# First norm, recurrent stage and one attention gate tile reordered in a hybrid decoder layer

## The edit

Three parts. In the first norm, the sink rows and the constants are loaded earlier in the queue; a small `memset` on GpSimd that reads block 1 (then block 3) stands ahead of the load of the value weights (then of all later weight loads); the exponentials of the sink rows and the tables from `lam` move to the end of the stage; and the loop is taken apart, so that block bi's transposes and moves are issued with the scaling of block bi+2, the statistics of bi+3 and the root of bi+3 between them. VectorE now moves out group 0 of each block and ScalarE groups 1 to 3. In the attention stage, gate tile 15 is no longer made beside the third group of heads, but at the head of the fourth group's stretch, ahead of the tiles 0 to 3 that were made there before; the rates of the interleaving follow. In the recurrent stage, the four exponentials of a round are issued one at a time behind later gate groups, and the second scan of a round moves behind the convolution and the first `gr` tile.

```diff
--- before.py
+++ after.py
@@ -473,12 +473,13 @@
         act(rs, var, AF.Sqrt, bias=eps_t[0:rs.ap[0][1], :])
         recip(rs, rs)
 
-    def norm_stats(x, n, slot, st):
+    def norm_stats(x, n, slot, st, root=True):
         for j in range(4):
             P.op("dve", lambda e, j=j: e.bn_stats(out=st[0:n, j, :], in_=x[0:n, j * 512:(j + 1) * 512]), [x[0:n, j * 512:(j + 1) * 512]], [st[0:n, j, :]])
         mvv = mv_all[0:n, slot, :]
         P.op("dve", lambda e: e.bn_aggr(out=mvv, in_=st[0:n].rearrange("p a b -> p (a b)")), [st[0:n]], [mvv])
-        sums_to_rstd(mv_all[0:n, slot, 0:1], mv_all[0:n, slot, 1:2], rs_all[0:n, slot:slot + 1])
+        if root:
+            sums_to_rstd(mv_all[0:n, slot, 0:1], mv_all[0:n, slot, 1:2], rs_all[0:n, slot:slot + 1])
 
     def norm_h(x, n, slot, g, b, dst):
         stt(x[0:n, :], x[0:n, :], mv_all[0:n, slot, 0:1], g[0:n, :], ALU.subtract, ALU.mult)
@@ -620,79 +621,96 @@
             def ld_x(bi):
                 src, n, col0, slot = blocks[bi]
                 load("sp", f"x{bi % 4}", xb[bi % 4][0:n, :], src)
+            def gate(bi, tile):
+                P.op("pool", lambda e: e.memset(tile, 0.0), [xb[bi % 4][:]], [tile])
+
             ld_x(0)
             load("sp", "cln", cln, cln_d)
             ld_x(1)
+            load("sp", "sk", lt[64:72, :], sink_d)
+            load("sp", "cst", cst[:], cst_d)
             ld_x(2)
             ld_x(3)
             load("sp", "cstb", cstb[:], cb_d)
-            load("sp", "cst", cst[:], cst_d)
             memset(eps_t[:], LN_EPS)
             memset(one_t[:], 1.0)
             wv = wv_f
+            gate(1, wv)
             load("pool", "wvf", wv, w_v_d)
-
-            def stage_a(bi):
+            gate(3, stg[:, 0, 0:16])
+
+            def stats_of(bi):
+                src, n, col0, slot = blocks[bi]
+                norm_stats(xb[bi % 4], n, slot, stats[bi % 2], False)
+
+            def root(bi):
+                src, n, col0, slot = blocks[bi]
+                act(rs_all[0:n, slot:slot + 1], mv_all[0:n, slot, 1:2], AF.Sqrt, bias=eps_t[0:n, :])
+
+            def normal(bi):
                 src, n, col0, slot = blocks[bi]
                 x = xb[bi % 4]
-                norm_stats(x, n, slot, stats[bi % 2])
+                recip(rs_all[0:n, slot:slot + 1], rs_all[0:n, slot:slot + 1])
                 ts(xn[bi % 3][0:n, :], x[0:n, :], mv_all[0:n, slot, 0:1], rs_all[0:n, slot:slot + 1], ALU.subtract, ALU.mult)
                 if bi + 4 < 9:
                     ld_x(bi + 4)
 
-            def stage_b(bi):
-                src, n, col0, slot = blocks[bi]
-                h = xn[bi % 3]
-                for g in range(4):
-                    bank = next_s()
-                    for j in range(4):
-                        kc = 4 * g + j
-                        o, i_ = bank[:, j * 128:j * 128 + n], h[0:n, kc * 128:kc * 128 + 128]
-                        P.op("pe", lambda e, o=o, i_=i_: e.transpose(out=o, in_=i_, identity=identf[0:n, 0:n]), [i_, identf[0:n, 0:n]], [o], signal=(j == 3))
-                    for j in range(4):
-                        kc = 4 * g + j
-                        o, i_ = hT[:, kc, col0:col0 + n], bank[:, j * 128:j * 128 + n]
-                        if g < 3:
-                            act(o, i_, AF.Identity, scale=ge_c[:, kc:kc + 1], bias=be_c[:, kc:kc + 1])
-                        else:
-                            ts(o, i_, ge_c[:, kc:kc + 1], be_c[:, kc:kc + 1], ALU.mult, ALU.add)
+            def turn(bi, g):
+                n = blocks[bi][1]
+                bank = next_s()
+                for j in range(4):
+                    kc = 4 * g + j
+                    o, i_ = bank[:, j * 128:j * 128 + n], xn[bi % 3][0:n, kc * 128:kc * 128 + 128]
+                    P.op("pe", lambda e, o=o, i_=i_: e.transpose(out=o, in_=i_, identity=identf[0:n, 0:n]), [i_, identf[0:n, 0:n]], [o], signal=(j == 3))
+                return bank
+
+            def leave(bi, g, bank):
+                n, col0 = blocks[bi][1:3]
+                for j in range(4):
+                    kc = 4 * g + j
+                    o, i_ = hT[:, kc, col0:col0 + n], bank[:, j * 128:j * 128 + n]
+                    if g == 0:
+                        ts(o, i_, ge_c[:, kc:kc + 1], be_c[:, kc:kc + 1], ALU.mult, ALU.add)
+                    else:
+                        act(o, i_, AF.Identity, scale=ge_c[:, kc:kc + 1], bias=be_c[:, kc:kc + 1])
+
+            memset(ones[:], 1.0)
+            memset(halo[:], 0.0)
+            memset(hlast[:], 0.0)
+            memset(VM[:], 0.0)
+            memset(KM[:], 0.0)
+            memset(hTm[:], 0.0)
+            for i in range(2):
+                memset(PM[i][:], 0.0)
+            stats_of(0)
+            root(0)
+            normal(0)
+            rope_tables("sp")
+            stats_of(1)
+            root(1)
+            normal(1)
+            stats_of(2)
+            root(2)
+            kt = None
+            for bi in range(9):
+                banks = [turn(bi, g) for g in range(3)]
+                leave(bi, 0, banks[0])
+                if bi + 2 < 9:
+                    normal(bi + 2)
+                if bi + 3 < 9:
+                    stats_of(bi + 3)
+                leave(bi, 1, banks[1])
+                leave(bi, 2, banks[2])
+                if bi >= 2:
+                    v_block(wv, bi - 2)
+                leave(bi, 3, turn(bi, 3))
+                if bi + 3 < 9:
+                    root(bi + 3)
                 if bi == 0:
-                    memset(hTm[:], 0.0)
                     copy(hTm[:, :, 0:16], hT[:, :, 0:16])
                     copy(hTm[:, :, 32:48], hT[:, :, 0:16])
-
-            def setup():
-                rope_tables("sp")
-                memset(ones[:], 1.0)
-                memset(halo[:], 0.0)
-                memset(hlast[:], 0.0)
-                memset(VM[:], 0.0)
-                memset(KM[:], 0.0)
-                ts(hbin_c[:], bin_c, 0.5, None, ALU.mult)
-                ts(hbra, hbra, 0.5, None, ALU.mult)
-                ts(hbri, hbri, 0.5, None, ALU.mult)
-
-            stage_a(0)
-            load("sp", "sk", lt[64:72, :], sink_d)
-            for i in range(2):
-                memset(PM[i][:], 0.0)
-                act(PM[i][64:72, :], lt[64:72, :], AF.Exp)
-            table("natural_log_exp_and_others")
-            act(cl[:], lam, AF.Exp, scale=-1.0)
-            act(cl[:], cl[:], AF.Ln, bias=ONE_T)
-            stage_a(1)
-            ts(hcl[:], cl[:], -4.0, None, ALU.mult)
-            ts(cl[:], cl[:], -8.0, None, ALU.mult)
-            kt = None
-            for bi in range(9):
-                if bi + 2 < 9:
-                    stage_a(bi + 2)
-                stage_b(bi)
                 if bi == 1:
-                    setup()
                     v_meta(wv)
-                if bi >= 2:
-                    v_block(wv, bi - 2)
                 if bi == 2:
                     kt = k_tiles()
                 if bi == 4:
@@ -704,11 +722,20 @@
                     kt(*chunks_m[1])
             v_block(wv, 7)
             table("natural_log_exp_and_others")
+            for i in range(2):
+                act(PM[i][64:72, :], lt[64:72, :], AF.Exp)
+            act(cl[:], lam, AF.Exp, scale=-1.0)
+            act(cl[:], cl[:], AF.Ln, bias=ONE_T)
             kt(*chunks_m[2])
             qc(1)
             for kh in range(4):
                 copy(KTP[:, kh, :], KT[:, kh, NT - 128:NT])
             copy(VtP[:], Vt[:, 7, :, :])
+            ts(hcl[:], cl[:], -4.0, None, ALU.mult)
+            ts(cl[:], cl[:], -8.0, None, ALU.mult)
+            ts(hbin_c[:], bin_c, 0.5, None, ALU.mult)
+            ts(hbra, hbra, 0.5, None, ALU.mult)
+            ts(hbri, hbri, 0.5, None, ALU.mult)
             qc = q_pair(0, 1)
             qc(0)
             qc(1)
@@ -847,8 +874,8 @@
                         tt(dst, z, g, ALU.mult)
                 ga_step(first, second, third)
 
-        rate[0] = 18.0 / 16.0
         for kh in range(3):
+            rate[0] = 18.0 / (16.0, 16.0, 14.0)[kh]
             att_q.extend(att_items(kh))
             budget[0] = 0.0
             qk = q_pair(kh + 1, 0)
@@ -861,7 +888,8 @@
             qk(0)
             qk(1)
             ga_tile(4 * kh + 6, False)
-            ga_tile(4 * kh + 7, False)
+            if kh < 2:
+                ga_tile(4 * kh + 7, False)
             ga_step(None, None, None)
             ga_step(None, None, None)
             drain()
@@ -901,26 +929,32 @@
             act(dst[:, cs:cs + n], b[:, 0:n], AF.Tanh, scale=0.5, bias=hb[:, ft:ft + 1])
 
         def decay(ft):
+
             f2 = ft % 2
-            u = ti[f2][:, 0:W]
+            u, t, a = ti[f2][:, 0:W], tr[f2][:, 0:W], a2[:, f2, 0:W]
             stt(u, u, 1.0, xc[:, f2, 0:W], ALU.add, ALU.mult)
-            t = tr[f2][:, 0:W]
-            act(a2[:, f2, 0:W], t, AF.Exp, scale=cl[:, ft:ft + 1], bias=cl[:, ft:ft + 1])
-            act(t, t, AF.Exp, scale=hcl[:, ft:ft + 1], bias=hcl[:, ft:ft + 1])
```

(21 more changed lines are left out.)

## What the kernel has to compute

```python
def hybrid_layer(h, ...):                      # h = layer_norm([meta | x]), T = 16 + 2048 rows, D = 2048
    z = h @ w_in + b_in                        # 12800 columns
    xr, gr, q, k, v, ga, mg = split(z)
    # branch A: conv -> RG-LRU -> SiLU gate -> projection
    xc = causal_depthwise_conv(xr, conv_w, conv_b)               # width 4
    gate_r, gate_i = sigmoid(blockdiag(xc, w_ra) + b_ra), sigmoid(blockdiag(xc, w_ri) + b_ri)
    log_a = 8 * gate_r * log_sigmoid(lam)
    a, mult = exp(log_a), sqrt(1 - exp(2 * log_a))               # mult = 1 at the first position
    hr = scan(h_t = a_t * h_(t-1) + mult_t * gate_i_t * xc_t)
    y_a = (hr * silu(gr)) @ w_rnn_out
    # branch B: rotary q, k; window of 128 keys, 16 meta tokens always visible,
    # one sink a head that joins the softmax's sum only; 32 q heads, 4 kv heads
    o = softmax_with_sink(q k^T / 8) v
    y_b = (o * silu(ga)) @ w_attn_out
    out = (sigmoid(g_A) * y_a + sigmoid(g_B) * y_b) @ w_o + b_o
    return layer_norm(2 ** 0.25 * h + out)     # the 16 meta rows are dropped
```

## Where the time went without the edit

| | before |
|---|---|
| median of 3 runs | 2497.35 us |
| the profiled execution, its own time | 2499.42 us |
| its span on the slowest core | 2497.8 us |
| spans of the 8 cores | 2489.4 to 2497.8 us |
| TensorE (PE) busy | 2336.3 us, 94% |
| VectorE (DVE) busy | 1316.6 us, 53% |
| ScalarE (ACT) busy | 841.6 us, 34% |
| chain that ended last, by engine | PE 75%, DVE 12%, ACT 5%, issue 4%, DMA 3% |
| mean granted TensorE clock, by core | 0.984 to 0.987 |

### Its profile

One profiled execution on the slowest core, in us unless ns is written; L12 is line 12 of the kernel. 1 busy time (PEld: TensorE's weight loads), 2 busy tenths in 40 slices (PEclk: granted clock), 3 DMA queues, 4 the chain that ended last, 5 costly groups with the idle time before them and its releaser, 6 DMA issues.

```text
span 2497.8 us, 32837 instructions; the slowest of 8 cores (2489.4 to 2497.8 us)
## 1 busy us (share of the span) xinstructions
PE 2336.3 (94%) x11560; PEld 1076.2 (43%) x11560; DVE 1316.6 (53%) x1719; ACT 841.6 (34%) x1355; POOL 173.6 (7%) x316
## 2 busy tenths in 40 slices
PE   1689999899989999999999999989999999999996
PEld 1444444444444444444445444334444444444443
DVE  3545665678764445411485556567777342111176
ACT  2326566655561013201000465665566100100100
POOL 0000000001100000010000000001100000100100
PEclk9799999999999999999999999999999999999998
DMA  7144433244337887674866434324343896654562
GB/s 175 45 81 75 77 65 60 48 73 70 68 57 197 223 200 170 137 122 84 198 233 142 82 63 77 64 47 75 70 76 60 211 228 127 110 96 77 87 227 102
DMA packets 93519, 279.72 MB, mean 112 GB/s; under 512 B 29336, under 2 KB 40344, under 8 KB 80928
## 3 DMA queue, kind: packets, MB, share of 16 engines
q0 software_dynamic: 44928, 160.45, 38.2%
q1 hardware_dynamic: 48144, 116.65, 13.6%
q10 hardware_dynamic: 288, 0.52, 0.1%
HBM read 388.71 MB, written 37.75 MB: 171 GB/s over the span
## 4 chain that ended last, share of the span: by engine, by line
PE 75%; DVE 12%; ACT 5%; issue 4%; DMA 3%; SPq 1%; DVEq 0%; ACTq 0%; POOL 0%; POOLq 0%
PE ps L427 74%; DVE s_all L415 6%; ACT s_all L401 4%; DVE s_all L937 3%; DMA s_all<-w_o 2%; DMA s_all<-sink_rows 1%; DVE s_all L411 1%; DVE s_all L478 1%; DVE s_all L418 1%; ACT L384 1%; SPq L548 1%; DMA s_all<-s_all 0%; PE ps L651 0%; PE ps L492 0%; DVEq L204 0%
## 5 line engine op out<-in xcount | busy, mean ns | idle before, releaser
L427 PE MATMUL ps<-s_all 128*128 128x512 bf16 (+6 forms) x11288 | 2308.1, 374 | 60.9 <-ACT s_all L401 20.2
L427 PEld LDWEIGHTS ps<-s_all 128*128 128x128 bf16 (+3 forms) x11288 | 1048.8, 99 | 1314.5 <-issue 228.7
L401 ACT ACTIVATE s_all<-ps,s_all 128x512 f32<-128x512 f32 (+4 forms) x540 | 292.9, 609 | 938.0 <-PE ps L427 769.1
L415 DVE SCALAR_TENSOR_TENSOR s_all<-s_all 128x1040 f32<-128x1040 f32 (+4 forms) x312 | 440.2, 1412 | 128.5 <-ACT s_all L401 110.0
L401 ACT ACTIVATE s_all<-s_all 128x512 f32<-128x512 f32 (+6 forms) x373 | 286.6, 779 | 351.3 <-DVE s_all L1129 248.3
L415 DVE SCALAR_TENSOR_TENSOR s_all<-s_all,ps 128x512 f32<-128x512 f32 x128 | 87.5, 686 | 539.3 <-PE ps L427 538.5
L401 ACT ACTIVATE s_all<-ps 128x512 bf16<-128x512 f32 (+3 forms) x392 | 211.5, 609 | 347.8 <-PE ps L427 323.1
L415 DVE SCALAR_TENSOR_TENSOR s_all<-ps,s_all 128x512 f32<-128x512 f32 (+3 forms) x276 | 192.1, 723 | 92.6 <-PE ps L427 45.7
L404 DVE TENSOR_TENSOR s_all<-s_all 128x512 bf16<-128x512 f32 (+3 forms) x266 | 178.6, 685 | 88.1 <-ACT s_all L401 62.2
L436 POOL DMA_DIRECT2D s_all<-w_in x196 | 111.0, 567 | 1592.1 <-PE ps L427 1544.4
L748 DVE TENSOR_TENSOR s_all<-s_all 128x1024 bf16<-128x1024 bf16 x124 | 85.5, 689 | 111.4 <-ACT s_all L401 111.1
(11 more groups left out here) (18 smaller groups left out, 114.4 us busy)
## 6 DMA issues: line engine op xcount, KB each, us to landing
s_all<-w_in POOLq DMA_DIRECT2D x196, 512.0 KB, 5.8
s_all<-x SPq DMA_DIRECT2D x32, 1024.0 KB, 8.0
s_all<-w_attn_out POOLq DMA_DIRECT2D x32, 512.0 KB, 6.1
s_all<-w_rnn_out POOLq DMA_DIRECT2D x32, 512.0 KB, 6.1
r_s<-s_all SPq DMA_DIRECT2D x16, 1024.0 KB, 5.7
s_all<-w_o POOLq DMA_DIRECT2D x32, 512.0 KB, 8.9
s_all<-r_s SPq DMA_DIRECT2D x16, 1024.0 KB, 6.6
out<-s_all SPq DMA_DIRECT2D x15, 1024.0 KB, 4.9
```

What stands on the lines that cost most here:

```text
L401: P.op("act", lambda e: e.activation(out=out, in_=in_, func=func, **kw), rd, wr)
L415: P.op("dve", lambda e: e.scalar_tensor_tensor(out=out, in0=a, scalar=s, in1=b, op0=op0, op1=op1), rd, [out])
L427: P.op("pe", lambda e: e.matmul(out, lhsT=lhsT, rhs=rhs, start=start, stop=stop), [lhsT, rhs], [out], signal=stop)
```

## Forecast, written ahead of the run

TensorE, busy for 2336.3 of 2497.8 us, was taken to set the time. The terms, 28 + 10 + 15 + 8 + 4 = 65 us, lead from 2497.35 to about 2432 us, range 2412 to 2455 us.

## Timing with the edit

The edit saved 4.0% of the run time.

The changed kernel takes 2398.44 us (median of 4 runs, 2397.89 to 2403.31), against 2497.35 us before; the ratio is 0.9604 with a 95% interval of 0.9588 to 0.9619. In some executions, whatever the kernel, the cores of one die show a lower granted clock and the time is longer (2912.8 us once for the kernel before, with one die at 0.81); the medians in this document leave these out.

A forecast was written before the change was run, and what follows sets the result against it.

The forecast's parts named there:

- the change can win only the gaps between its matmuls: Whole kernel: TensorE is busy for 2336.3 of 2497.8 us and no matmul is removed, so only its gaps can shrink.
- The sink rows: First norm: loading these rows early and using them at the stage's end gives back about 28 of 39.7 us.
- The loop: First norm: issuing the root and the normalising a step ahead saves about 10 of 26.1 us of waits.
- blocks that come late: First norm: the loop's saving of about 10 us is less if blocks 4 to 8 now arrive too late.
- The recurrent stage: Recurrent rounds: the scan behind the convolution gives about 15 us, shorter matmul waits for ScalarE perhaps 8 us.
- the 8 us given to issuing the exponentials one at a time: Recurrent rounds: matmuls' waits for ScalarE, 20.2 us, lose perhaps 8 us, as no exponential stands ahead of paired evictions.
- The gate tile: Attention stage: two more matmul groups for the last heads hide the mask product's 9.6 us of waits, about 4 us back.

## Review

### Why the prediction was right in most of its mechanisms and too small in its sum

**The main cause of the measured outcome.** The change closes waits of TensorE in three places, and each part alone, put into the kernel before, showed its share: the sink rows' work moved to the end of the norm 2474.1 us (24 us less than the 2498.0 us of its series), the second scan behind the convolution 2468.6 us (29 us less), the gate tile moved to the fourth group 2480.2 us (19 us less than its series' 2499.25). By the first mask product of the attention stage, at 154.2 us with the sink rows' work moved and at 129.3 us in the changed kernel, the new loop with its early loads and gates brings another 25 us. That makes 97 us of the 99 measured; the late exponentials are a small rest.

**The step that failed: "the change can win only the gaps between its matmuls".** The prediction added up waits, 65 us, and held TensorE's busy time for fixed. The gaps did close by about what was forecast, 75.7 us against 65. But the same 11560 matmuls also took 26.0 us less, 2310.3 instead of 2336.3 us: 7.4 us less in the first norm, 7.4 us in the groups of heads beside the moved tile (both passes), and 11.1 us in the rest, most of it in and behind the recurrent rounds of pass 0. Busy time holds two things that shrink with the gaps:

- Matmuls at the lower clock. In the old norm loop TensorE waited several times in each block, and from 62 to 125 us the granted clock was 0.78 of full speed, part of the stretch at 1.2 GHz and part at 2.4. The 16 products of a value block took, ahead of the change at 103 us and after it at 66 us:

```profile
103.35 3.62 PE L427 MATMUL ps<-s_all 128*128 128x256 bf16 x16
```

```profile
65.97 1.91 PE L427 MATMUL ps<-s_all 128*128 128x256 bf16 x16
```

- Matmuls held back by their outputs' way out. In one recurrent round of pass 0, before and after, the clock granted is 1.00 in both and the matmuls are the same 186:

```profile
569.20:604.43 35.23, 32.51 (x186) 17.49 (x184) 26.34 (x31) 20.17 (x29) 3.40 (x5) 1.00 0.40 68
```

```profile
536.96:568.41 31.45, 31.45 (x186) 17.94 (x184) 26.32 (x32) 20.18 (x30) 2.64 (x5) 1.00 0.44 77
```

The round is 3.78 us shorter: 2.72 us of gaps, and 1.06 us by which the same matmuls are "busy" for less time. That this is pacing by ScalarE's evictions is my reading of it; no run measured it by itself. The Trainium skill, Perfetto Trace Analysis, "Identifying the Most-Contended Engine", says that the matmul busy share is not a good measure of how close TensorE is to its limit, because pipelined matmuls look smaller in the trace. This case agrees with the warning, not with its reason: the share moved only from 94% to 96%, and 26.0 us of the busy time before was time that the same matmuls did not need after.

**The sink rows: right.** The prediction expected 28 us back of TensorE's one wait of 39.7 us for ScalarE. Moving that work alone cut the wait to 16.8 us and brought the first mask product of the attention 22.6 us earlier. The mechanism is that of a queue: ScalarE had nothing to do for 30.68 us but wait for a small load behind the large ones, with the root that TensorE's blocks needed next in line. The Trainium skill, PSUM — Partial Sum Buffer, "Engine vs sequencer instructions", calls the queues of ScalarE, VectorE and GpSimd strictly first in, first out; for ScalarE the trace agrees, since block 1's root, with its statistics done at 19.76 us, ran at 43.68 us, behind the exponentials.

**The loop: mis-sized.** Issuing root and scaling a step ahead was put at 10 us. Between the run with the sink rows' work alone and the changed kernel without its gates, the idle time up to the first mask product fell by 10.5 us, as forecast, and the matmul time by 10.8 us, which was not in the sum. The prediction allowed for blocks that come late, and some did: in the changed kernel the statistics of one block waited 6.71 us for its load, and TensorE 7.08 us behind it. Holding the weights back was worth little: without the two gates the kernel took 2401.4 us, 3 us more than with them, within the measurement. Holding them back cut TensorE's first long wait from 20.5 to 7.4 us, and most of that went again, to the late block and to a wait of 4.1 us for the value weights.

**The recurrent stage: right in place, 23 us forecast, about 34 us measured** (25.5 and 8.6 us in the two passes' rounds). The second scan behind the convolution, alone, removed the whole 18.6 us of TensorE's waits for the cast (the convolution's output made bf16 for the gate products), and part of the waits for ScalarE besides, because VectorE comes sooner to the outputs of the `gr` tile and so frees the buffers that ScalarE's next tanh needs (ScalarE's idle time ahead of that tanh fell from 8.97 to 5.05 us in a round). What failed is the 8 us given to issuing the exponentials one at a time, which priced TensorE's waits for ScalarE apart from those for the cast. Both lie on one loop: cast, gate products, their tanh, VectorE's convolutions and scans, next cast. Spread out alone in the kernel before, the exponentials closed 7.1 us of waits for ScalarE in pass 0, and the waits for the cast grew by 7.4 us. In pass 1, where there were none of the former, an exponential right ahead of the last tanh made a round 0.75 us longer and more, and the kernel took 2508.0 us, 10 us more. With the scan out of that loop the same edit is harmless or a little good: without it the changed kernel took 2402.9 us against 2398.4, and its rounds in pass 0 were 0.9 us longer.

**The gate tile: mis-sized, 4 us forecast, 19 us measured.** The 5.3 us wait for a mask product stood behind two convolutions: VectorE worked on them from 436.8 to 448.5 us, and the product came after. The wait closed, but so did waits for ScalarE (20.2 to 16.0 us with the tile moved alone), and the matmuls behind the wait no longer ran at a granted clock of 0.73: total matmul time 7.1 us less. The prediction priced a part of 9.6 us of waits and left out that in each pass a starved stretch follows (in pass 1, behind a wait of 3.7 us, the granted clock was 0.66 from 1650 to 1660 us); in the changed kernel the four groups up to the first scan are 9.8 us shorter in pass 0 and 8.0 us in pass 1.

### What to carry to other kernels

Price a gap on TensorE with what follows it: read the granted clock of the windows behind it, and compare the time of the same group of matmuls there and in a dense stretch, because the busy time that a wait spoils does not show among the waits. In a queue that runs in order, work that waits for a slow load belongs behind all that doesn't need it. Before work on one engine is spread out, follow the chain that ends at the wait: spreading the exponentials was a loss until the chain they lengthened no longer ended at TensorE. Waits that lie on one loop are not priced one by one: closing the one lengthens the other.

### What the runs showed of the hardware that was not expected

A wait of TensorE costs more than its length. Before the change it waited 5.3 us for a mask product ending at 449.3 us; in the 10 us that follow, the granted clock was 0.73 and 38 matmuls ran, where 48 ran, at 0.83, in the same window with the tile moved and the waits there at 1.0 us and less. In the norm the waits of the old loop, 3 to 5 us in a block, went (with the sink rows' work moved) with a granted clock of 0.62 from 44 to 62 us and 0.82 from 62 to 110 us, and with the new loop without gates it was 1.00 in both. With the gates it was 0.74 from 44 to 62 us, behind a wait of 7.08 us for a late block that ended at 47.85 us, and still the first mask product came 3.5 us earlier with them.
